# Opening of the first two tiles by feature halves, and the last output columns in quarters, in a hybrid retention and window-attention layer

**Profiler page.** The page is one execution under the profiler, slowest core; times in us unless marked ns, Lnnn a source line. Parts: engine busy times, 40 slices in busy tenths (PEclk is TensorE's granted clock), DMA queues, the critical chain, the costliest instruction groups (busy, mean ns, idle before and its releaser), DMA issues.

```text
span 1814.1 us, 32003 instructions
## 1 busy us (share of the span) xinstructions
PE 1776.6 (98%) x10196; PEld 1475.4 (81%) x10196; DVE 1126.5 (62%) x2490; ACT 555.2 (31%) x1966; POOL 115.1 (6%) x277
## 2 busy tenths in 40 slices
PE   5999999999999999999989999999999999999997
PEld 2788888888888888888868888888888888888885
DVE  3765566655666556656766656656656666566566
ACT  3322122212222122213344434434333334344342
POOL 1000000000000000010000000000000000000000
PEclk8999999999999999999999999999999999999999
DMA  9666555555555545544765565565565665665655
GB/s 373 203 175 173 162 129 152 138 138 137 132 150 129 148 132 137 149 113 131 230 186 155 163 191 153 157 190 146 162 189 145 172 173 148 185 167 147 192 145 143
DMA packets 488482, 296.66 MB, mean 164 GB/s; under 512 B 348634, under 2 KB 423594, under 8 KB 487412
## 3 DMA queue, kind: packets, MB, share of 16 engines
q1 hardware_dynamic: 488436, 296.08, 58.9%
HBM read 174.27 MB, written 121.71 MB: 163 GB/s over the span
## 4 chain that ended last, share of the span: by engine, by line
PE 89%; issue 3%; DVE 2%; DMA 2%; SPq 1%; ACT 1%; POOL 0%; POOLq 0%; DVEq 0%; ACTq 0%
PE bank L1386 78%; PE bank L1600 2%; PE bank L1570 2%; PE bank L1493 2%; PE bank L1491 2%; PE bank L1485 2%; PE bank L1479 2%; DVE wl L320 1%; SPq L429 1%; DMA aqk_scratch<-aqk_row 0%; DMA hf<-h_scratch 0%; SPq L517 0%; PE bank L1395 0%; DMA xp<-xn_scratch 0%; ACT p_in L805 0%
## 5 line engine op out<-in xcount | busy, mean ns | idle before, releaser
L1386 PE MATMUL bank<-wh,hh 128*128 128x512 f32 x1576 | 396.2, 393 | 8.6 <-DVE g_t L1207 3.7
L1386 PE MATMUL bank<-wl,hh 128*128 128x512 f32 x1576 | 390.9, 390 | 0.8 <-DVE wl L320 0.8
L1386 PE MATMUL bank<-wh,hl 128*128 128x512 f32 x1576 | 390.2, 389 | 0.0
L1386 PEld LDWEIGHTS bank<-wl,hh 128*128 128x128 f32 x1576 | 296.7, 188 | 63.0 <-DVE wl L320 1.2
L1386 PEld LDWEIGHTS bank<-wh,hh 128*128 128x128 f32 x1576 | 291.4, 189 | 69.0 <-issue 7.1
L1386 PEld LDWEIGHTS bank<-wh,hl 128*128 128x128 f32 x1576 | 296.4, 188 | 61.6
L729 ACT ACTIVATE hf<-xn,tiny_a 128x128 f32<-128x128 f32 (+1 forms) x248 | 98.6, 480 | 356.1 <-DVE xn L957 356.1
L1386 PE MATMUL bank<-wh,yh 128*128 128x512 f32 x528 | 131.5, 390 | 0.0
L1386 PE MATMUL bank<-wh,yl 128*128 128x512 f32 x528 | 131.2, 389 | 0.0
L1386 PE MATMUL bank<-wl,yh 128*128 128x512 f32 x528 | 131.1, 389 | 0.0
L1386 PEld LDWEIGHTS bank<-wh,yh 128*128 128x128 f32 x528 | 98.8, 188 | 21.3 <-issue 0.6
(11 more groups left out here) (170 smaller groups left out, 2341.7 us busy)
## 6 DMA issues: line engine op xcount, KB each, us to landing
xt<-in_x_prompt SPq DMA_DIRECT2D x64, 512.0 KB, 3.8
p_scratch<-p_in SPq DMA_DIRECT2D x264, 96.0 KB, 1.8
p_in<-p_scratch SPq DMA_DIRECT2D x66, 384.0 KB, 3.5
h_scratch<-hf SPq DMA_DIRECT2D x33, 512.0 KB, 2.9
hf<-h_scratch SPq DMA_DIRECT2D x33, 512.0 KB, 4.9
out<-xt SPq DMA_DIRECT2D x32, 512.0 KB, 4.4
xn_scratch<-xn SPq DMA_DIRECT2D x31, 512.0 KB, 2.9
xp<-xn_scratch SPq DMA_DIRECT2D x124, 128.0 KB, 2.9
```

Source lines behind the costliest of these rows:

```text
L1386: ins = mm(out, a[:, k, :], b[:, k, :], start=first and n == part[0] and k == chunks[0], stop=last and n == part[-1] and k == chunks[-1])
```

**Timings so far.**

- median of 3 runs: 1813.45 us
- profiled execution's own time: 1815.9 us
- its span in the profile: 1814.1 us
- TensorE matmul (PE) busy: 98% of the span
- VectorE (DVE), ScalarE (ACT), GpSimd (POOL) busy: 62%, 31%, 6%
- PE busy from 20 to 25 us, 25 to 30 us, 60 to 65 us: 2.13, 3.05, 3.86 of 5 us
- DMA busy share from 5 to 50 us: 0.99 to 1.07
- PE busy from 1805 us to the end at 1814.1 us: 0.69 of 9.1 us

**Task.**

```python
mod = silu(c) @ w_ada + b_ada                     # w_ada 1024 x 3072
shift, scale, gate = split(mod, 3)
h = rmsnorm(x, norm_g) * (1 + scale) + shift      # x: rows x 1024
z = h @ w_in                                      # 1024 x 3328
rq, rk, rv, rg, aq, ak, av, ag = split(z)         # four groups of 512 first
r_out = head_norm(retention(rope(rq), rope(rk), rv)) * silu(rg)
a_out = window_attention_with_sinks(aq, ak, av) * silu(ag)
x = x + gate * (concat([r_out, a_out]) @ w_out)
y = rmsnorm(x, final_g)
```

**Change tried.** Opening: the eight pieces of w_ada are cut by output features, so that four pieces give shift and scale of one half of the features; behind them come the first-half pieces of all four weight groups (4 x 1 MB), then the second half of w_ada, then the four second-half pieces. Both tiles 0 and 1 are opened together in one order of TensorE's work; tile 1's x is held in xp. The bank of each group's result is chosen by tile and group. Closing: the last 512 columns of the last tile go to two banks of 256 columns each, are added and squared separately, the constant of the mean is added ahead, and the final scaling and store of the sample rows are made in two halves. Core of the diff:

```diff
-        x_banks = (xb0, xb1), (out_b, upd_b)
+        x_banks = (xb0, xb1), (qs_b, ky_b)
+        hf_first = [hf, xp[:, :].rearrange("p (k r) -> p k r", k=KC)]
...
-        pieces = [("ada", w_ada_k[:, k, 0:2 * D]) for k in range(KC)]
-        pieces += [("w", w_in_k[:, 4 * s:4 * s + 4, off:off + COLS], g, 4 * s)
-                   for g, off in enumerate((OFF_RQ, OFF_RK, OFF_RV, OFF_RG)) for s in range(2)]
+        w_ada_h = w_ada_k[:, :, 0:2 * D].rearrange("p k (m h c) -> p k m h c", m=2, h=2)
+        ada_halves = [[("ada", [w_ada_h[:, k, :, h, :] for k in (2 * s, 2 * s + 1)]) for s in range(4)] for h in range(2)]
+        w_halves = [[("w", w_in_k[:, 4 * h:4 * h + 4, off:off + COLS], g, 4 * h)
+                     for g, off in enumerate((OFF_RQ, OFF_RK, OFF_RV, OFF_RG))] for h in range(2)]
+        pieces = ada_halves[0] + w_halves[0] + ada_halves[1] + w_halves[1]
+        FIRST_ADA, FIRST_W = ((0, 1, 2, 3), (8, 9, 10, 11)), ((4, 5, 6, 7), (12, 13, 14, 15))
+        FIRST_GATE = len(pieces)
...
+        def z_bank(i, t, g):
+
+            if static(i) and t <= 1:
+                return ((za0, za1, xb0, qs_b), (ky_b, xb1, za0, za1))[t][g]
+            return (za0, za1)[g % 2]
+
+        def swap_of(i, t):
+
+            return (upd_b, xb0)[t] if static(i) and t <= 1 else xb1
+
+        def turned_banks(t):
+
+            return (out_b, upd_b) if t == 0 else (qs_b, ky_b)
...
-            for n in range(4, FIRST_W + 2):
-                load_piece(sp, n)
-            sp.wait_ge(xn_done, 1)
-            sp.dma_start(xt0[:, :], x_prompt[P:2 * P, :]).then_inc(x_loaded, 16)
-            for n in range(FIRST_W + 2, FIRST_W + 4):
+                for h in range(2):
+                    sp.dma_start(bias_rows[64 + 32 * j + 2:64 + 32 * j + 3, h * KV:(h + 1) * KV],
+                                 norm_g[:, h * COLS + j * KV:h * COLS + (j + 1) * KV]).then_inc(mod_loaded, 16)
+            load_piece(sp, 4)
+            sp.dma_start(xp[:, :], x_prompt[P:2 * P, :]).then_inc(x_loaded, 16)
+            for n in range(5, 12):
                 load_piece(sp, n)
             sp.dma_start(rope[:, :], rope_tab[0]).then_inc(rope_loaded, 16)
             sp.dma_start(decay[:, :], decay_tab).then_inc(tab_loaded, 16)
             sp.dma_start(qdec[:, :], qdec_tab.partition_broadcast(P)).then_inc(tab_loaded, 16)
             sp.dma_start(vdec, vdec_tab).then_inc(tab_loaded, 16)
-            for n in range(FIRST_W + 4, FIRST_GATE):
+            for n in range(12, FIRST_GATE):
                 load_piece(sp, n)
...
+            def evacuate(t):
+
+                act.wait_ge(x_transposed, t + 1)
+                for half in range(2):
+                    last = nc.scalar.activation(hf_first[t][:, 4 * half:4 * half + 4, :].rearrange("p k r -> p (k r)"),
+                                                x_banks[t][half][:, :], ACT.Copy)
+                last.then_inc(x_evacuated, 1)
+
+            def modulate_second(half):
+
+                act.wait_ge(mod_ready, half + 1)
+                act.wait_ge(x_evacuated, 2)
+                for k in range(4 * half, 4 * half + 4):
+                    last = nc.scalar.activation(hf_first[1][:, k, :], hf_first[1][:, k, :], ACT.Identity,
+                                                bias=h_shift[:, k, 0:1], scale=h_scale[:, k, 0:1])
+                if half == 0:
+                    last.then_inc(h1_front, 1)
                 else:
-                    wait(act, x_turned, t - 1)
+                    last.then_inc(h_done, 2)
...
             square(0, 0)
-            split_hi(act, FIRST_W)
-            act.wait_ge(mod_ready, 1)
-            modulate(0, 0, chunks=range(KC // 2, KC))
-            split_hi(act, FIRST_W + 1)
+            evacuate(0)
+            split_hi(act, FIRST_W[0][0])
             square(0, 1)
-            for n in range(FIRST_W + 2, FIRST_W + 4):
+            split_hi(act, FIRST_W[0][1])
+            evacuate(1)
+            modulate_second(0)
+            for n in FIRST_W[0][2:4] + FIRST_W[1][0:2]:
+                split_hi(act, n)
+            modulate_second(1)
+            for n in FIRST_W[1][2:4]:
                 split_hi(act, n)
             phase_tiles(act, slot, SAMPLE + 1, lead=3)
...
+                    wait(pool, fsq0_done, t - 2)
+                    nc.gpsimd.tensor_tensor(meansq, ssq[:, 0:1], norm_eps, ALU.add).then_inc(fmean_done, 1)
                     wait(pool, fsq_done, t - 2)
+                    wait(pool, fmean_done, t - 2)
+                    nc.gpsimd.tensor_tensor(meansq, meansq, ssq[:, 1:2], ALU.add).then_inc(fsum_done, 1)
+                    wait(pool, fsum_done, t - 2)
+                    if static(i) and t - 3 == SAMPLE:
+                        pool.wait_ge(fsq_last_done, 1)
+                        nc.gpsimd.tensor_tensor(meansq, meansq, ssq_last, ALU.add).then_inc(fsum_done, 1)
+                        pool.wait_ge(fsum_done, t - 1)
                     wait(pool, fin_done, t - 3)
-                    nc.gpsimd.tensor_tensor(meansq, ssq[:, 0:1], ssq[:, 1:2], ALU.add).then_inc(fsum_done, 1)
-                    wait(pool, fsum_done, t - 2)
-                    nc.gpsimd.tensor_tensor(meansq, meansq, norm_eps, ALU.add).then_inc(fmean_done, 1)
-                    wait(pool, fmean_done, t - 2)
                     nc.gpsimd.tensor_tensor(rstd, meansq, neg_half[:, 0:1], ALU.pow).then_inc(frstd_done, 1)
...
-                    nc.scalar.activation(squares[:, COLS:D], xr[:, COLS:D], ACT.Square, scale=D ** -0.5, accum_out=ssq[:, 1:2]).then_inc(fsq_done, 1)
+                    if static(i) and t - 3 == SAMPLE:
+                        for n, (sums_of, done) in enumerate(((ssq[:, 1:2], fsq_done), (ssq_last, fsq_last_done))):
+                            row = slice(COLS + n * KV, COLS + (n + 1) * KV)
+                            act.wait_ge(x1_added, t - 2 + n)
+                            nc.scalar.activation(squares[:, row], xr[:, row], ACT.Square, scale=D ** -0.5, accum_out=sums_of).then_inc(done, 1)
+                    else:
+                        nc.scalar.activation(squares[:, COLS:D], xr[:, COLS:D], ACT.Square, scale=D ** -0.5, accum_out=ssq[:, 1:2]).then_inc(fsq_done, 1)
...
+            modulation(0)
+            modulate_first(0)
+            split_half(0, 0)
+            split_lo(dve, FIRST_W[0][0])
+            normalise(0, 1)
+            split_lo(dve, FIRST_W[0][1])
+            dve.wait_ge(h1_front, 1)
+            split_half(1, 0)
+            for n in FIRST_W[0][2:4]:
                 split_lo(dve, n)
+            modulation(1)
+            modulate_first(1)
+            split_half(0, 1)
+            for n in FIRST_W[1][0:3]:
                 split_lo(dve, n)
+            rotate_queries(0, 0)
+            split_lo(dve, FIRST_W[1][3])
+            dve.wait_ge(h_done, 2)
+            split_half(1, 1)
+            rotate_keys(0, 0)
+            dve.wait_ge(tab_loaded, 48)
+            dve.wait_ge(q_turned, 1)
+            V.tensor_tensor(q_t[:, :], turned_banks(0)[0][:, :], qdec[:, :], ALU.mult).then_inc(qt_done, 1)
+            decay_values(0, 0)
+            gate_values(0, 0)
+            dve.wait_ge(state_loaded, 16)
+            for h in range(RH):
+                V.tensor_scalar(state_s[:, h * DK:(h + 1) * DK], state_s[:, h * DK:(h + 1) * DK],
+                                GAMMA[h] ** -HALF, None, ALU.mult)
             phase_tiles(dve, slot, SAMPLE + 1, lead=3)
...
+                for n, cols in enumerate(last_quarters if static(i) and t == SAMPLE + 2 else (slice(0, COLS),)):
+                    row = slice(COLS + cols.start, COLS + cols.stop)
+                    wait(dve, o1_ready, t - 1 + n)
+                    out = last_bank(n) if static(i) and t == SAMPLE + 2 else out1_b[:, cols]
+                    V.tensor_tensor(o_part[:, cols], out, out_gate[:, row], ALU.mult).then_inc(o1_read, 1)
+                    wait(dve, o1_read, t - 1 + n)
+                    V.tensor_tensor(xr[:, row], xr[:, row], o_part[:, cols], ALU.add).then_inc(x1_added, 1)
...
-                    V.scalar_tensor_tensor(xts[1 - u][:, :], xts[1 - u][:, :], rstd, fin_g[:, :], ALU.mult, ALU.mult).then_inc(fin_done, 1)
+                    for cols in (slice(0, COLS), slice(COLS, D)) if static(i) and t - 3 == SAMPLE else (slice(0, D),):
+                        V.scalar_tensor_tensor(xts[1 - u][:, cols], xts[1 - u][:, cols], rstd, fin_g[:, cols],
+                                               ALU.mult, ALU.mult).then_inc(fin_done, 1)
...
+            def dense_half(t, g, h, part):
+
+                hi_sem, lo_sem = ((hi_front, lo_front), (hi_done, lo_done))[h]
+                n = split_no[FIRST_W[h][g]] + 1
+                first, last = h == 0 and part[0] == 0, h == 1 and part[-1] == 1
+                for p in part:
+                    if p == 0:
+                        pe.wait_ge(w_hi_done, n)
+                        pe.wait_ge(hi_sem, t + 1)
+                    if p == 2:
+                        pe.wait_ge(lo_sem, t + 1)
```

(150 more changed lines are left out.)

249 lines of the change are left out of this document (106 added, 143 removed).

**Outcome.** New time over old: 1.0063, so slower.

The changed kernel took 1824.55 us (median of 4 runs, 1821.87 to 1826.86), the kernel before 1813.32 us beside it: ratio 1.0063, 95% interval 1.005 to 1.0075, slower by 11.2 us. The forecast of 1814.0 us, with a range that ended at 1817.5 us, missed it.

A forecast was written before the change was run, and what follows sets the result against it. TensorE was taken to set the time once tile 1 runs, leaving only the opening and closing to gain. 1813.45 us, plus 1.2 to 2.4 for tile 2's late start, minus 1.0 for the closing: 1814.0 us, range 1810.5 to 1817.5.

The forecast's parts named there:

- tanh: ScalarE's tanh for tile 0, behind the half groups and turnings of TensorE: start at about 68.3 us instead of 61.62 us.
- the closing: From last matmul to the final store's issue, 4.7 us before: 256-column halves, one early sum and split scaling save about 1.0 us.
- tile 2's chain: Tile 2's square through split, behind tile 0's tanh: takes 20.9 us, ends last at 89.2 us.
- the 2.4 us: Start of tile 2 on TensorE: 2.4 us later than before, since its chain ends at 89.2 us.
- the transfers: Opening loads: idle about 2 us as w_ada's second half waits for VectorE; tile 0's last low part at about 60 us, before 57.6.
- two half groups and two turnings: TensorE after the rest of tile 0's last group: 5.4 us of tile 1's half groups and 1.2 us of turnings, to about 67.7 us.
- TensorE's gain: TensorE in the opening: without other waits it would reach tile 2 at about 85 us, against 86.86 us.
- The step with no row behind it: Tile 2's late start: perhaps half of the 2.4 us is won by smaller waits.
- the 4.4 us that the forecast had: Kernel before, tile 2's chain from 61.62 to 82.49 us: 4.4 us to spare.

**Why the prediction was wrong.**

The forecast was a sum: tanh (ScalarE's first step on tile 0's gate) at 68.3 us, plus 20.9 us for tile 2's preparation, makes tile 2 start 2.4 us late; half of that is perhaps won back; the closing gives 1.0 us. That made 1814.0 us, no change that counts. Measured were 1824.55 us against 1813.32 us.

**The main cause.** Tile 2's own preparation (square, normalise, store, load in blocks, turn, modulate, split: 21 us) hangs behind tile 0's tanh, as it did before. What is new is that opening two tiles together puts 48 matmuls of tile 1 ahead of that tanh, 24 of them behind the last weight piece. In the changed kernel tanh starts at 72.66 us instead of 61.62 us, the low part of tile 2's rows ends at 93.70 us, and TensorE, done with tile 1 at 89.4 us, stands idle for 5.71 us. It then runs tile 2's first 24 matmuls in 7.6 instead of 5.4 us at a low clock. With TensorE itself 2.5 us later (89.4 against 86.9 us), these 5.7 and 2.1 us make the 10.35 us by which the retention step behind those 24 matmuls is late (102.65 against 92.30 us). Moving nothing but tile 2's square and normalise ahead of that tanh left the kernel 6.2 us above the kernel before instead of 11.2 us (1818.93 us): 5.0 us are shown to be this chain's. That the clock's 2.1 us come with them is read from the rows; with the preparation moved forward tile 2's first eight matmuls took 2.06 instead of 3.75 us, and no run changed the clock alone.

**What was right.** It was forecast that tile 2's chain, not TensorE, would end last, and that it takes 20.9 us from tanh; it took 21.0 us. The closing was forecast at 1.0 us: alone it measured 1811.67 against 1812.70 us, and the traces show 8.4 against 6.6 us from the last eviction to the end, less 0.3 us for the narrower matmuls.

**Where the 2.4 us went wrong.** The forecast delay of 2.4 us became 10.35 us by three terms that were too small: tanh came 4.4 us later than forecast, tile 1's v_dec and v_row stood behind the preparation (1.4 us), and the low clock cost 2.1 us. Together they are 7.9 us. Each is taken up below.

**The tanh was put 4.4 us too early** (68.3 us forecast, 72.66 us measured). The first term in it, the transfers, was estimated to stand idle for 2 us: they stood for some 3.4 us, the first piece of w_ada came at 9.62 instead of 8.55 us, and the last four weight pieces came only from 50.02 us on. The last piece was taken up at 58.48 instead of 51.99 us, and its low part ended at 64.5 instead of 57.6 us, where 60 us was forecast. That is the whole 4.4 us: the term behind it, two half groups and two turnings, was about right, since tanh came 8.2 us after that low part and 8.3 us were forecast. In the kernel before it was 4.0 us, so 6.9 us of tanh's 11.0 us go along with late weights and 4.1 us with the order. The shares are not two independent causes: with the whole w_ada loaded first, the low part of the last piece ended at 60.8 us and tanh still came at 71.57 us, since TensorE was busy without a gap.

**TensorE's gain did not exist.** It was to reach tile 2 at about 85 us without other waits; it ended tile 1 at 89.4 us. From 20 to 85 us it stood idle as long as before (65 us less 55.04 and 54.90 us busy), at the same mean clock. The first row is the kernel before, the second the changed one:

```profile
20.00:85.00 65.00, 54.90 (x260) 41.92 (x261) 45.52 (x70) 27.05 (x36) 5.90 (x6) 0.92 0.80 276
```

```profile
20.00:85.00 65.00, 55.04 (x288) 42.04 (x289) 38.40 (x64) 23.01 (x25) 3.78 (x6) 0.92 0.76 262
```

Its longest waits in the changed kernel are 2.91 us before the first half group, 2.69 us near 50 us for the late weights (with a granted clock of 0.66 from 50 to 55 us) and 1.90 us at 74 us for tile 0's gate, which itself waits for the late tanh.

**The step with no row behind it** was the last one, that half of the 2.4 us would be won back by smaller waits: its sign was wrong. Two costs were left out. Between the split and TensorE stand v_dec and v_row of tile 1, which VectorE and ScalarE do behind the split: 95.07 instead of 93.70 us. In the kernel before v_row ended at 83.73 us and TensorE came at 86.86 us, so 3.1 us were to spare and not the 4.4 us that the forecast had. And the clock: after the idle time the first eight matmuls took 3.75 us, and the stretch from 90 to 100 us had a granted clock of 0.66, a mean of the levels 1.2 and 2.4 GHz. The Trainium skill, in "TensorE: Matmul & The Clock Gate", Part 1, states that the gate has only these two states, and gives 426.7 and 215.7 ns from start to start of 512-column matmuls. The trace agrees roughly: (98.62 - 95.07) / 8 = 444 ns here, 227 ns at full clock.

**What stays open.** In the profiled execution the 9.9 us of loss at the end of phase A (883.9 against 874.0 us) became 6.0 us at the end of the span (1820.1 against 1814.1 us); the closing explains 1.4 us. Near the passage to phase B that execution gained a further 3.0 us: the same group of phase B starts at 971.85 against 964.91 us, 6.9 us late. For 1.6 us of them the rows show the reason. The kernel before ran 16 matmuls in 5.4 us there (first two rows), the changed kernel in 3.8 us:

```profile
952.28 2.55 PE L1386 MATMUL bank<-wh,hh 128*128 128x512 f32 x8 [2.86 <-DVE g_t L1207]
954.63 3.18 PE L1386 MATMUL bank<-wl,hh 128*128 128x512 f32 x8
```

```profile
960.83 2.12 PE L1489 MATMUL bank<-wh,hh 128*128 128x512 f32 x8 [1.98 <-DVE g_t L1305]
962.78 1.98 PE L1489 MATMUL bank<-wl,hh 128*128 128x512 f32 x8
```

The median is 11.2 us late, not 6.0 us, because the two profiled executions lie at opposite ends: the one of the kernel before took 1815.9 us, 2.6 us over its median, the one of the changed kernel 1821.87 us, the shortest of its four. Whether the others lack that gain is not shown. Even the best mended opening (tile 2's square and normalise earlier, and the third weight piece split earlier: 1817.42 us) stays 4.7 us above the kernel before; its retention step of tile 2 is 2.8 us late, and the rest was not traced to a place.

**What to carry to other kernels.**

When work of the next unit is pulled forward to fill an engine, look for what starts only after the work that it now stands in front of. Here a 21 us preparation that needed nothing of the pulled-up matmuls hung behind them, only because its first step stood behind a tanh that itself stood behind them. Move the head of the longest chain first and the filler second, and count a bubble before a TensorE stretch at more than its length when the rows show the clock falling behind it. An earlier transfer helps only down to the next consumer that holds the buffer.

**What the runs showed of the hardware.**

- After 1.3 to 2.1 us of idle time before tile 2 (three kernels) the first eight 512-column matmuls took 2.06 to 2.09 us; after 3.9 to 5.7 us (five kernels) 3.2 to 3.75 us. With tile 2's square moved forward, turning the keys before tile 1's last half group ended TensorE's work on tile 1 earlier (87.6 against 89.9 us), and the retention step of tile 2 came later (98.66 against 97.53 us), with the longer idle time and the slower start behind it (one execution of each; by the medians the later one was the faster kernel, 4.9 against 6.2 us above the kernel before). The length of the idle time alone does not settle it: at the passage to phase B, 16 such matmuls took 5.4 us after 1.97 us of it (the new closing alone), and 3.8 us after 2.99 us (the whole w_ada loaded first) and after 1.98 us (the changed kernel).
- Small GpSimd operations beside VectorE's subtracts were slow: with tile 2's square moved forward the add of one column took 2.08 us, started 0.25 us after VectorE's 2.29 us subtract, and 0.19 us elsewhere in the same run. In the kernel before the power of one column took 2.49 us beside two such subtracts (4.49 us) and 0.55 us elsewhere.
- The first 1 MB piece of w_ada in runs of 2 KB instead of 8 KB was there at 9.62 instead of 8.55 us, and the next came 2.6 instead of 2.4 us later. Each piece was also issued as two transfers instead of one (eight issues in 5.0 us, before four in 2.2 us), and no run separates the two.
